# Whole 8 KB-row slots for the computed experts' tiles, dots interleaved from the first selection, a third slot set for the last value quads

### What is the reference?

```python
q = (tf @ w_q).reshape(T, PEER_HEADS, 2, PEER_HALF)
s = jnp.einsum('thpd,hpnd->thpn', q, sub_keys)
sv, si = lax.top_k(s, PEER_TOPK)
...                                   # top 16 of the 16 x 16 sums -> top_s, idx
g = jax.nn.softmax(top_s, axis=-1)
u = u_tab[ic]
act = jax.nn.gelu(jnp.einsum('cd,chkd->chk', xc, u))
w = gc * act
out = jnp.einsum('chk,chkd->cd', w, v_tab[ic])
```

### What does the change do?

The tiles of the computed experts are fetched whole, in rows of 8 KB, into five slots (all four `w_ring` buffers and one piece of `mixer`); the first four are issued amid the query projection, three of them to further pieces of `mixer`. The second projection uses two whole slots. The first value gather now waits for the end of `up`. One selection precedes the first dot, and a further one follows every seventh dot. From quad 58 on the slots come in three sets, the third of which is the ring of u rows.

```diff
+TAIL_QUAD = 58
+def quad_set(k):
+    return k % 2 if k < TAIL_QUAD else (k - TAIL_QUAD) % 3
-def early_slot(n):
+def u_slot(n):
     return n % EARLY_USLOTS if n < EARLY else n % USLOTS
+def d_slot(n):
+    if n < 3:
+        return 5 + n
+    return (n - 3) % 5 if n < DENSE else 1 + n % 2
+PREFETCH_CHUNK = 6
+SELECT_DOTS = {7 * w - 5: w for w in range(1, HEADS)}
-        d_rows = [w_ring[:, i // 2, i % 2 * DHALF:(i % 2 + 1) * DHALF] for i in range(DSLOTS)]
+        v_rows = [...] + u_rows[0:4]
+        d_rows = [mixer[:, DENSE * TOK:DENSE * TOK + D]] + [w_ring[:, i, :] for i in range(4)] \
+            + [mixer[:, i * D:(i + 1) * D] for i in (0, 1, 3)]
 # sync: weight chunks of the query projection, then the tiles
                 sp.dma_start(w_ring[:, n % WSLOTS, :], w_chunks[2 * KC + n]).then_inc(s_w[n % WSLOTS], 16)
+                if n == PREFETCH_CHUNK:
+                    sp.wait_ge(s_h2scaled, KC)
+                    for m in range(4):
+                        sp.dma_start(d_rows[d_slot(m)], dense[m]).then_inc(s_d[d_slot(m)], 16)
-            for n in range(2 * 2 * DENSE):
-                if n < DSLOTS:
-                    sp.wait_ge(s_w_used, 4 * KC - WSLOTS + n // 2 + 1)
+            for n in range(4, 2 * DENSE):
+                if n < 8:
+                    sp.wait_ge(s_w_used, 4 * KC - WSLOTS + n - 4 + 1)
                 else:
-                    sp.wait_ge(s_d_used, n - DSLOTS + 1)
-                sp.dma_start(d_rows[n % DSLOTS], dense[n]).then_inc(s_d[n % DSLOTS], 16)
+                    sp.wait_ge(s_d_used, last_user(d_slot, n) + 1)
+                sp.dma_start(d_rows[d_slot(n)], dense[n]).then_inc(s_d[d_slot(n)], 16)
 # gpsimd, gather_v(k)
                 if k == 0:
-                    pool.wait_ge(s_w_used, 4 * KC)
+                    pool.wait_ge(s_d_used, DENSE)
-                if k >= 2:
-                    quads_done(pool, k - 2)
+                earlier = [m for m in range(k) if quad_set(m) == quad_set(k)]
+                if quad_set(k) == 2 and not earlier:
+                    pool.wait_ge(s_u_used, GATHERS)
+                elif earlier:
+                    quads_done(pool, earlier[-1])
 # tensor
-                if k == 59:
+                if k == TAIL_QUAD:
                     row_weight(HEADS - 1)
 # vector
             select(0)
-            select(1)
             for n in range(GATHERS):
-                u, i = divmod(n, TOPK)
-                if i == 0 and 2 * u + 2 < HEADS:
-                    select(2 * u + 2)
                 dot(n)
-                if i == 7 and 2 * u + 3 < HEADS:
-                    select(2 * u + 3)
+                if n in SELECT_DOTS:
+                    select(SELECT_DOTS[n])
```

More of the change, by code:

```diff
@@ L40 @@
 ASLOTS = 4
-EARLY_USLOTS, USLOTS, VSLOTS, DSLOTS = 6, 4, 8, 4
-DHALF = D // 2
+EARLY_USLOTS, USLOTS, VSLOTS = 6, 4, 8
 PICKS = PH * TOPK
@@ L112, in row_place, with quad_turn, turn, last_user @@
     return i % 4 * 4 + i // 4
+def quad_set(k):
+    return k % 2 if k < TAIL_QUAD else (k - TAIL_QUAD) % 3
+def quad_turn(k):
+    return sum(quad_set(m) == quad_set(k) for m in range(k + 1))
 def quad_after(k):
     return EARLY + 3 * k
-def early_slot(n):
+def u_slot(n):
     return n % EARLY_USLOTS if n < EARLY else n % USLOTS
[L125 to L132, removed]
+def d_slot(n):
+    if n < 3:
+        return 5 + n
+    return (n - 3) % 5 if n < DENSE else 1 + n % 2
+def turn(slot_of, n):
+    return sum(slot_of(m) == slot_of(n) for m in range(n + 1))
+def last_user(slot_of, n):
+    users = [m for m in range(n) if slot_of(m) == slot_of(n)]
     return users[-1] if users else None
@@ L202, in build @@
         x2_second = first[:, 0:D]
-        fin_second = ada_ring[:, 0, :]
+        fin_second = w_ring[:, 0, :]
         h_raw = mixer[:, 7696:7696 + KC * (TOK + 1)].rearrange("p (k t) -> p k t", k=KC)
@@ L212, in build @@
         v_rows = [keys_sb[:, :], mixer[:, DENSE * TOK:DENSE * TOK + D], w_ring[:, 2, :], w_ring[:, 3, :]] \
-            + halves_of(hT[:, :, :]) + halves_of(mixedT[:, :, :])
-        d_rows = [w_ring[:, i // 2, i % 2 * DHALF:(i % 2 + 1) * DHALF] for i in range(DSLOTS)]
+            + halves_of(hT[:, :, :]) + halves_of(mixedT[:, :, :]) + u_rows[0:4]
+        d_rows = [mixer[:, DENSE * TOK:DENSE * TOK + D]] + [w_ring[:, i, :] for i in range(4)] \
+            + [mixer[:, i * D:(i + 1) * D] for i in (0, 1, 3)]
         EXTRA = DENSE * TOK + D
@@ L372, in build @@
         s_u = [sem(f"s_u{i}") for i in range(EARLY_USLOTS)]
-        s_v = [sem(f"s_v{i}") for i in range(VSLOTS)]
-        s_d = [sem(f"s_d{i}") for i in range(DSLOTS)]
+        s_v = [sem(f"s_v{i}") for i in range(3 * 4)]
+        s_d = [sem(f"s_d{i}") for i in range(8)]
         s_u_used, s_v_quad, s_acc, s_d_used = sem("s_u_used"), sem("s_v_quad"), sem("s_acc"), sem("s_d_used")
@@ L540, in gather_u @@
                     pool.wait_ge(s_uidx, n // TOPK + 1)
-                if last_user(n) is not None:
-                    pool.wait_ge(s_u_used, last_user(n) + 1)
-                g.indirect_dma_start(u_rows[early_slot(n)], None, peer_u,
+                if last_user(u_slot, n) is not None:
+                    pool.wait_ge(s_u_used, last_user(u_slot, n) + 1)
+                g.indirect_dma_start(u_rows[u_slot(n)], None, peer_u,
                                      bass.IndirectOffsetOnAxis(ap=u_idx[:, n:n + 1], axis=0),
-                                     bounds_check=NKEY * NKEY - 1, oob_is_err=False).then_inc(s_u[early_slot(n)], 16)
+                                     bounds_check=NKEY * NKEY - 1, oob_is_err=False).then_inc(s_u[u_slot(n)], 16)
             def gather_v(k):
@@ L557, in gather_v @@
                     pool.wait_ge(s_u_used, EARLY)
-                if k >= 2:
-                    quads_done(pool, k - 2)
+                earlier = [m for m in range(k) if quad_set(m) == quad_set(k)]
[3 more added lines that the diff above has]
+                    quads_done(pool, earlier[-1])
                 for g_ in range(4):
-                    slot, at_ = k % 2 * 4 + g_, w * TOPK + 4 * g_ + b
+                    slot, at_ = quad_set(k) * 4 + g_, w * TOPK + 4 * g_ + b
                     g.indirect_dma_start(v_rows[slot], None, peer_v,
@@ L800, in up @@
                     pe.wait_ge(s_upgelu, n - 1)
[L801 to L808, removed]
+                pe.wait_ge(s_d[d_slot(n)], 16 * turn(d_slot, n))
+                for k in range(KC):
+                    last = mm(bank[DENSE_BANKS[n % 2]][:, 0:TOK], d_rows[d_slot(n)][:, k * P:(k + 1) * P], hT[:, k, :],
+                              start=(k == 0), stop=(k == KC - 1))
+                last.then_inc(s_d_used, 1)
             def expert_map(t):
@@ L860, in down_pair @@
                 j, pair = divmod(n, DENSE // 2)
-                m = 2 * DENSE + n
+                m = DENSE + n // 2
                 if n == 0:
@@ L866, in down_pair @@
                     pe.wait_ge(s_down, 4 * j)
-                pe.wait_ge(s_d[m % DSLOTS], 16 * (m // DSLOTS + 1))
+                if n % 2 == 0:
+                    pe.wait_ge(s_d[d_slot(m)], 16 * turn(d_slot, m))
                 for x in range(2):
@@ L870, in down_pair @@
                         last = mm(bank[DENSE_BANKS[c // 2]][:, c % 2 * TOK:(c % 2 + 1) * TOK],
-                                  d_rows[m % DSLOTS][:, x * 512 + c * P:x * 512 + (c + 1) * P],
+                                  d_rows[d_slot(m)][:, (n % 2 * 2 + x) * 512 + c * P:(n % 2 * 2 + x) * 512 + (c + 1) * P],
                                   arena[:, 2 * pair + x, :], start=(pair == 0 and x == 0 and c % 2 == 0),
                                   stop=(pair == DENSE // 2 - 1 and x == 1), skip_group_check=True)
-                last.then_inc(s_d_used, 1)
+                if n % 2:
+                    last.then_inc(s_d_used, 1)
             def x2_rows(n):
@@ L894, in value_quad @@
                 for g_ in range(4):
-                    pe.wait_ge(s_v[k % 2 * 4 + g_], 16 * (k // 2 + 1))
+                    pe.wait_ge(s_v[quad_set(k) * 4 + g_], 16 * quad_turn(k))
                 for q in range(4):
@@ L902, in value_quad @@
                                   value_w[w % 2][:, at_:at_ + GROUP],
-                                  v_rows[k % 2 * 4 + g_][:, q * 512:(q + 1) * 512],
+                                  v_rows[quad_set(k) * 4 + g_][:, q * 512:(q + 1) * 512],
                                   start=(w % PH == 0 and b == 0), stop=(w % PH == PH - 1 and b == 3))
@@ L1134, in up @@
             def up(n):
-                act.wait_ge(s_d_used, 2 * n + 2)
+                act.wait_ge(s_d_used, n + 1)
                 fn(arena[:, n, :], bank[DENSE_BANKS[n % 2]][:, 0:TOK], ACT.Gelu_apprx_tanh).then_inc(s_upgelu, 1)
@@ L1594, in dot @@
                     dve.wait_ge(s_secondout if t else s_htok, 4)
-                slot = early_slot(n)
-                dve.wait_ge(s_u[slot], 16 * slot_turn(n))
+                slot = u_slot(n)
+                dve.wait_ge(s_u[slot], 16 * turn(u_slot, n))
```

(9 more changed lines are left out.)

### What did one profiled run look like?

How to read it: one execution, slowest core, us unless ns; L and a number is a source line. 1 busy time by engine, 2 the same in 40 slices (tenths; PEclk the granted TensorE clock), 3 DMA queues, 4 the chain that set the end, 5 groups by cost and what they waited for, 6 DMA issues and landing times.

```text
span 1735.9 us, 18786 instructions
## 1 busy us (share of the span) xinstructions
PE 1344.2 (77%) x6900; PEld 940.3 (54%) x6900; DVE 1194.4 (69%) x2071; ACT 191.3 (11%) x401; POOL 888.1 (51%) x603
## 2 busy tenths in 40 slices
PE   5878997999999999974245666777767586778775
PEld 4447786887888888851013333344444353445432
DVE  7869898876599999986678787754434354444342
ACT  2013664002111111110000000000000000000000
POOL 3401232332145555554768888875654555546642
PEclk8998998999999999986667677688988888889987
DMA  9997887898688999988999999999999999999996
GB/s 374 414 420 307 332 322 294 361 422 341 228 307 332 369 374 365 392 342 328 388 365 346 373 395 386 363 395 403 395 411 400 391 389 402 389 392 399 401 349 255
DMA packets 117300, 633.90 MB, mean 365 GB/s; under 512 B 30154, under 2 KB 30410, under 8 KB 49866
## 3 DMA queue, kind: packets, MB, share of 16 engines
q0 software_dynamic: 73728, 397.69, 58.0%
q1 hardware_dynamic: 43488, 235.09, 34.4%
HBM read 769.84 MB, written 2.10 MB: 445 GB/s over the span
## 4 chain that ended last, share of the span: by engine, by line
DMA 32%; DVE 30%; POOL 16%; issue 13%; PE 8%; ACT 1%; POOLq 0%; SPq 0%; DVEq 0%; ACTq 0%
DMA ada_ring<-in_peer_u,lru_sq 21%; DVE ada_ring L1597 9%; DMA ada_ring<-in_w_ada 6%; PE ps L599 6%; DVE ada_ring L1231 5%; POOL ada_ring L543 5%; POOL hT L562 3%; DVE mixedT L1597 3%; DMA mixedT<-in_peer_v,sqsum 3%; POOL w_ring L562 2%; POOL mixedT L562 2%; PE ps L901 1%; POOL keys_sb L562 1%; POOL mixer L562 1%; DVE picks L1536 1%
## 5 line engine op out<-in xcount | busy, mean ns | idle before, releaser
L543 POOL DMA_INDIRECT ada_ring<-in_peer_u,lru_sq x230 | 400.3, 1741 | 373.0 <-DVE picks L1597 287.3
L1597 DVE CUSTOM_DVE_ANT_0 ada_ring<-ada_ring,first 128x2048 f32<-128x2048 f32 x128 | 290.2, 2291 | 312.9 <-DMA ada_ring<-in_peer_u,lru_sq 312.8
L901 PE MATMUL ps<-keys_sb,mixer 128*32 128x512 f32 x256 | 164.6, 804 | 166.5 <-DMA w_ring<-in_peer_v,sqsum 166.5
L901 PE MATMUL ps<-hT,mixer 128*32 128x512 f32 x512 | 166.5, 810 | 153.2 <-DMA mixedT<-in_peer_v,sqsum 153.2
L1597 DVE CUSTOM_DVE_ANT_0 ada_ring<-ada_ring,silu_row 128x2048 f32<-128x2048 f32 x102 | 230.4, 2290 | 52.9 <-DMA ada_ring<-in_peer_u,lru_sq 52.5
L1231 DVE CUSTOM_DVE_ANT_0 ada_ring<-ada_ring,silu_row 128x2048 f32<-128x2048 f32 x96 | 224.9, 2352 | 34.6 <-DMA ada_ring<-in_w_ada 33.8
L870 PE MATMUL ps<-mixer,w_ring 128*128 128x256 f32 x1024 | 232.8, 386 | 7.5 <-DVE x2T L1637 7.5
L870 PEld LDWEIGHTS ps<-mixer,w_ring 128*128 128x128 f32 x1024 | 194.3, 192 | 53.1 <-issue 17.9
L806 PE MATMUL ps<-hT,w_ring 128*128 128x256 f32 x1024 | 221.9, 379 | 0.7 <-ACT first L1119 0.7
L599 PE MATMUL ps<-hT,w_ring 128*128 128x256 f32 x960 | 215.5, 385 | 2.8 <-DMA w_ring<-in_w_chunks 2.0
L806 PEld LDWEIGHTS ps<-hT,w_ring 128*128 128x128 f32 x1024 | 194.2, 190 | 27.2 <-ACT first L1119 0.9
(11 more groups left out here) (257 smaller groups left out, 1558.0 us busy)
## 6 DMA issues: line engine op xcount, KB each, us to landing
ada_ring<-in_w_ada SPq DMA_DIRECT2D x96, 1024.0 KB, 10.0
w_ring<-in_dense SPq DMA_DIRECT2D x128, 512.0 KB, 7.9
w_ring<-in_w_chunks SPq DMA_DIRECT2D x48, 1024.0 KB, 8.7
w_ring<-in_w_qkv SPq DMA_DIRECT2D x16, 640.0 KB, 11.6
ada_ring<-in_peer_u,lru_sq POOLq DMA_INDIRECT x230, 12.9
x2T<-in_xT SPq DMA_DIRECT2D x1, 2048.0 KB, 8.4
first<-in_gates SPq DMA_DIRECT2D x1, 1024.0 KB, 13.6
keys_sb<-in_keys SPq DMA_DIRECT2D x1, 1024.0 KB, 18.0
```

Of the source, the lines that this page charges most:

```text
L543: g.indirect_dma_start(u_rows[early_slot(n)], None, peer_u, bass.IndirectOffsetOnAxis(ap=u_idx[:, n:n + 1], axis=0), bounds_check=NKEY * N ...
L901: last = mm(bank[ACC_BANKS[q]][g_ * GROUP:(g_ + 1) * GROUP, :], value_w[w % 2][:, at_:at_ + GROUP], v_rows[k % 2 * 4 + g_][:, q * 512:(q + ...
L1597: v.tensor_tensor_reduce(u_rows[slot], u_rows[slot], h_token[t], 1.0, 0.0, ALU.mult, ALU.add, dots[t][:, m:m + 1]).then_inc(s_u_used, 1)
```

### What were the times without the change?

| what | value |
|---|---|
| median of 3 runs | 1732.41 us (1729.44 to 1734.86) |
| the profiled execution's own time | 1737.76 us |
| its span, first to last instruction | 1735.9 us, mean granted PE clock 0.879 |
| PE busy | 1344.2 us, 77% of the span |
| DVE busy | 1194.4 us, 69% |
| POOL busy | 888.1 us, 51% |
| moved by DMA | 633.90 MB, mean 365 GB/s |
| gathers (software queue) | 397.69 MB |
| tiles, weights (hardware queue) | 235.09 MB |
| PE matmuls of `up` (L806) | 221.9 us busy, 0.7 us idle before them |

### Faster or slower?

About level: a run takes 0.48% less time than it did.

The kernel now takes 1725.9 us (median of 12 runs, 1719.41 to 1732.38) against 1734.69 us for the kernel before (12 runs, 1728.53 to 1737.04). The ratio is 0.9952, with a 95% interval of 0.9936 to 0.9968, so 5.5 to 11 us are gained.

What follows compares the result with a forecast made beforehand. PE's first projection, with DVE nearly full, was taken to bound the kernel to about 762 us, then nearly full DMA. Rows 3 us plus tail 9 us gave 12 us: 1732 - 12 = 1720 us, range 1708 to 1734.

Steps and rivals of the forecast that it cites:

- The tail: Last quads: a third set of slots saves up to 14 us over five quads, counted as 9 us.
- the late opening of the third set: Last quads: the third set opens only when all dots are done, so 9 us is taken instead of 14.
- The saving per quad: Last five quads: from about 10.7 us per quad to 7.9 us by bytes, 2.8 us saved on each.
- The longer rows: Second projection's 33.5 MB in full-DMA stretch: 8 KB rows save 0.11 us per MB, 3.7 us, taken as 3.
- The terms counted as zero: Up to about 762 us: fetching four tiles early and starting dots after one selection, each counted as zero gain.
- Early tiles: Four tiles fetched early fill a DMA gap at 440:460; PE holds the projection to near 762 us, so zero gain.
- an earlier start of the dots: Dots start after one selection; first value gather and row gathers behind it wait for the projection's end, so zero gain.
- DVE was forecast 5 us ahead: First projection: dots after one selection fill DVE's wait for scores, putting it about 5 us ahead, worth nothing.
- The way to slower: First projection: 1 MB tile bursts delay row gathers and dots; first quads 15 us later, about 1738 us; slower overall 0.09.

### Why the prediction came out right, and where its terms were off

The forecast was 12 us off the time before, 1720 us; the gain measured is 8.8 us in the medians, 1725.9 us, and 10.1 us in a second measurement. Of the 5.9 us between 1720 and 1725.9, 2.7 come from the time before, which measured 1734.69 us and not 1732. The main cause of the gain is the third set of slots for the last quads (a quad is four gathers of value rows, summed by PE; a set is the four slots they land in). Put alone into the kernel before it brought 7.4 us (1736.1 to 1728.74 us, ratio 0.9957); taken alone from the changed kernel it left a ratio of 0.9985 instead of 0.9952, 2.6 us of gain.

**The tail.** The forecast gave the tail 9 us: quads 10.7 us apart with two sets could come down to 7.9 us, and the late opening of the third set takes some of that back. The 10.7 us was misread: it is half the distance between the starts of the gathers into one set, and their landings (1683.60, 1704.84 and 1724.84 us) are 21.2 and 20.0 us apart, 10.3 us per quad. Measured from quad 59 to 63 the pitch went from 10.3 to 8.8 us, and the stretch from the last dot to the end from 60.0 to 52.5 us. That is 7.5 us: the mechanism was right, the term too large by 1.5. The late opening was sized well: POOL waits 5.2 us for the last dot before it may fill the third set, and the forecast had taken off 5, from 14 to 9. The saving per quad was not: 1.5 us instead of 2.8, as the pitch does not get down to the floor by bytes. Of the 7.5 us, 5.8 lie between the starts of quads 59 and 63 and 1.7 behind the start of quad 63 (10.9 us before, 9.2 now). There the granted clock of PE was 0.72 before (1720:1736 us) and 0.93 now (1700:1718); whether that is the reason was not tested.

**The longer rows.** The forecast priced them at 0.11 us per MB, from the direct queue against the gathers, and took 3 us for the second projection's tiles. Where DMA is full the direct queue took 2.58 us per MB before and 2.46 after, but before also needed twice as many transfers. With transfers of the same size it took 2.50 with rows of 4 KB and 2.43 with 8 KB, so 0.07 us per MB, or 2.3 us on 33.5 MB. The Trainium skill, in DMA: Bandwidth & Descriptors, section Specifications, gives 512 B as the least transfer for line rate. Rows of 4 KB still cost about 3% more here than rows of 8 KB (2.50 against 2.43 us per MB), and the measurement decides. With the second projection's rows alone put back to 4 KB the kernel took 1728.37 us beside 1724.98 us for the unaltered one; 3.4 us of medians agree with the term, but the intervals of the two ratios overlap, so the gain of the rows is likely and not shown. The stretch between the first value gather and the last dot is 4 to 12 us shorter in the traces with 8 KB rows there (904.6 to 912.1 us, against 916.4 to 916.7 with 4 KB). More than the rows' own time may be gained, and what the rest is was not found; yet the whole change without the third set took only 2.6 us (0.2 to 4.9) off the median.

**The terms counted as zero.** Early tiles and an earlier start of the dots were said to be worth nothing, since PE ends the first projection near 762 us either way and the first value gather waits for that. For the end of the projection the traces bear this out: the first dot came 28.6 us earlier, the projection's last matmul at 759.2 us instead of 760.9, and with both parts undone at 758.3. The first value gather came at 760.4 us, after POOL had stood idle for 2.3 us, at the place where it has to wait for the end of the projection; with both parts undone it came at 760.1 us, right behind a u gather that had waited for a dot. So DVE was as close to the limit as PE, and the earlier dots took about 1 us out of its way. The size zero is not confirmed. With both undone the kernel took 1731.41 us, ratio 0.9975 (0.9962 to 0.9988), against 0.9952 and 0.9935 in the two measurements of the changed kernel; that would be 4 to 7 us. Yet with two sets kept to the end and all the rest of the change in place the kernel was only 2.6 us faster than before, and in the trace with both parts undone most of the longer time lies behind 1000 us, where the instructions are the same. How much these two parts are worth stays open, between nothing and some microseconds.

DVE was forecast 5 us ahead at the end of the first projection. It was less: the last dot whose row lies in `mixedT` starts at 749.7 us instead of 750.6. DVE's 20.1 us of waits for scores (420 to 500 us) became 16.3 us of waits for the first gathered rows, in these rows of the waits, before and after (420 to 560 us):

```profile
DVE picks L1493 <- ACT first L1119: 20.1, 3, 13.4
```

```profile
DVE ada_ring L1623 <- DMA ada_ring<-in_peer_u,lru_sq: 16.3, 3, 12.1
```

**The way to slower.** Bursts of tiles were feared to hold up the gathered rows, and then DVE and the first quads. That did not happen with rows of 8 KB. A near relative did when all tiles came in rows of 2 KB: the early tiles then delayed the next weight chunk, PE stood 9.5 us, the first projection ended 14 us later, and the kernel took 1748.62 us. So the early fetch has less room than the forecast saw: a chunk queued behind the early tiles can come too late.

### What carries over to other kernels?

At the end of a ring, where each refill waits for its consumer, read the pitch of one slot set and compare it with bytes over the full DMA rate: the gap is what another set can win, less the wait until its memory is free. Here that is 2.4 us on each of five quads less 5.2 us, an estimate of 6.8 us; 7.4 to 7.5 us were measured. Before crediting an engine's earlier start, look for what the stage's end waits on; here 28 us of earlier dots left the end of the stage where it was. When a gain is half a per cent, split it by a stretch of the trace with clear marks (here last dot to end, 60.0 against 52.5 us), because single spans vary by as much as the gain.

### What did the runs show of the hardware?

A row cost a fixed time on the direct queue. In the packet records of 800:1600 us the median data packet (one row) took 84 ns with 2 KB rows, 159 ns with 4 KB and 309 ns with 8 KB. That is 9 ns for each row and 75 ns for every 2 KB; the 4-byte packets, 16 to a transfer, took 9 ns too. By the queue's share of the time it was 2.68 us per MB with 2 KB rows (8.8% of 800 us for 26.24 MB), 2.50 with 4 KB and 2.42 to 2.46 with 8 KB, all in transfers of 1 MB. The kernel before, with 4 KB rows in transfers of 0.5 MB, took 2.58, and 2.55 with the third set alone. The expectation for 2 KB rows, 0.35 us per MB over 8 KB, took its step from the kernels before and after and came out too large: 0.22 to 0.26 was measured.

Short rows cost more in latency than in rate. Beside the gathers, whose rows are 8 KB, a tile of 1 MB took 9.1 us from issue to landing with 8 KB rows, 11.4 us with 4 KB and 15.2 us with 2 KB (medians of the tiles in 800:1600 us).

After a stand of 9.5 us for a late weight chunk PE's granted clock was 0.89 and 0.86 of full (2.4 GHz) in the two windows of 20 us around it, and 1.00 ahead of it.
